# The key-key and query-key products of a chunk as one 256-column product on split operands

**Profile.** The page is one execution under the profiler, slowest core; times in us unless marked ns, Lnnn a source line. Parts: engine busy times, 40 slices in busy tenths (PEclk is TensorE's granted clock), DMA queues, the critical chain, the costliest instruction groups (busy, mean ns, idle before and its releaser), DMA issues.

```text
span 2724.3 us, 50329 instructions
## 1 busy us (share of the span) xinstructions
PE 2699.8 (99%) x19808; PEld 2288.8 (84%) x19808; DVE 1425.8 (52%) x3633; ACT 973.5 (36%) x3158; POOL 397.6 (15%) x238
## 2 busy tenths in 40 slices
PE   7999999999999999999999999999999999999998
PEld 6888888888888888888888888888888888888887
DVE  6677777333366666612236667661224666665012
ACT  4554555432243444421124444442112344444101
POOL 4333343343100100000000101000000010000000
PEclk9999999999999999999999999999999999999999
DMA  7554455687733333355563233325545333333564
GB/s 247 186 189 162 171 182 195 243 286 277 262 125 115 112 127 126 111 197 206 184 218 129 98 124 127 129 98 212 209 177 213 118 113 126 127 112 115 182 229 170
DMA packets 79001, 458.43 MB, mean 168 GB/s; under 512 B 13232, under 2 KB 17456, under 8 KB 31792
## 3 DMA queue, kind: packets, MB, share of 16 engines
q1 hardware_dynamic: 65664, 427.85, 44.0%
q10 hardware_dynamic: 13104, 27.36, 2.9%
HBM read 352.42 MB, written 102.76 MB: 167 GB/s over the span
## 4 chain that ended last, share of the span: by engine, by line
PE 97%; DMA 1%; DVE 0%; issue 0%; POOL 0%; ACT 0%; POOLq 0%; SPq 0%; ACTq 0%; DVEq 0%
PE bank L1302 25%; PE bank L1304 24%; PE bank L1303 24%; PE bank L1447 5%; PE bank L1431 3%; PE bank L1412 2%; PE bank L1400 2%; PE bank L1494 1%; PE bank L1470 1%; PE bank L1552 1%; PE bank L1478 1%; PE bank L1486 1%; PE bank L1543 1%; PE bank L1533 1%; PE bank L1528 1%; PE bank L1549 1%
## 5 line engine op out<-in xcount | busy, mean ns | idle before, releaser
L1302 PE MATMUL bank<-hT_hi,w_sl 128*128 128x512 f32 x2112 | 873.0, 413 | 0.0
L1304 PE MATMUL bank<-hT_hi,w_sl 128*128 128x512 f32 x2112 | 827.6, 392 | 0.0
L1303 PE MATMUL bank<-hT_lo,w_sl 128*128 128x512 f32 x2112 | 825.6, 391 | 0.0
L1304 PEld LDWEIGHTS bank<-hT_hi,w_sl 128*128 128x128 f32 x2112 | 396.8, 188 | 86.9
L1302 PEld LDWEIGHTS bank<-hT_hi,w_sl 128*128 128x128 f32 x2112 | 398.3, 189 | 71.8 <-issue 0.7
L1303 PEld LDWEIGHTS bank<-hT_lo,w_sl 128*128 128x128 f32 x2112 | 398.8, 189 | 65.6 <-issue 0.7
L434 POOL TENSOR_TENSOR w_sl<-w_raw,w_sl 128x1024 fp32r<-128x1024 f32 x90 | 217.4, 2420 | 396.8 <-ACT w_sl L515 386.8
L980 DVE SCALAR_TENSOR_TENSOR area<-zraw,stc,area 128x512 f32<-128x512 f32 x288 | 220.1, 764 | 4.2
L1447 PE MATMUL bank<-area 64*64 64x128 f32 (+3 forms) x3072 | 195.3, 244 | 1.3 <-issue 1.2
L863 DVE TENSOR_SCALAR area<-bank 128x128 f32<-128x128 f32 (+1 forms) x328 | 103.6, 316 | 163.9 <-PE bank L1447 121.7
L1447 PEld LDWEIGHTS bank<-area 64*64 64x64 f32 x3072 | 147.1, 135 | 1.8 <-issue 1.6
(11 more groups left out here) (225 smaller groups left out, 4636.5 us busy)
## 6 DMA issues: line engine op xcount, KB each, us to landing
w_sl<-saved_w SPq DMA_DIRECT2D x270, 1024.0 KB, 4.8
saved_w<-w_sl SPq DMA_DIRECT2D x90, 1024.0 KB, 4.8
w_raw<-in_w_tiles SPq DMA_DIRECT2D x90, 512.0 KB, 5.9
area<-in_x ACTq DMA_DIRECT2D x4, 2048.0 KB, 10.1
area<-in_x ACTq DMA_DIRECT2D x14, 512.0 KB, 8.0
out_y<-area ACTq DMA_DIRECT2D x3, 2048.0 KB, 8.2
bias_sb<-in_bias ACTq DMA_DIRECT2D x32, 128.0 KB, 2.2
out_y<-area SPq DMA_DIRECT2D x4, 512.0 KB, 2.7
```

The lines of the kernel that those rows point to most:

```text
L1302: pe.matmul(dst, a_hi, b_hi, start=first, stop=False)
L1303: pe.matmul(dst, a_hi, b_lo, start=False, stop=False)
L1304: return pe.matmul(dst, a_lo, b_hi, start=False, stop=last)
```

**Starting point.**

| what | value |
|---|---|
| measured time | 2725.41 us (median of 3) |
| span of the profiled execution | 2724.3 us |
| TensorE (PE) busy | 2699.8 us, 99% |
| VectorE (DVE) busy | 1425.8 us, 52% |
| ScalarE (ACT) busy | 973.5 us, 36% |
| GpSimd (POOL) busy | 397.6 us, 15% |
| granted TensorE clock | 0.999 of full |
| PE in the chain that ended last | 97% |

**Computes.**

```python
qkv = silu(causal_depthwise_conv(concatenate([qa, ka, va]), conv_w))
qa = l2_normalize(qa); ka = l2_normalize(ka)
...
kb = kc * bc[..., None]
n_mat = where(strict, -einsum('nbhid,nbhjd->nbhij', kb, kc) * decay, 0)   # key-key
t_mat = ...   # inverse of the triangle by repeated squares of n_mat
qk = einsum('nbhid,nbhjd->nbhij', qc, kc) * decay                         # query-key
def step(state, ...):
    v_new = u_i - w_i @ state
    o_i = qg_i @ state + qk_i @ v_new
    state = state * exp(gl_i) + kd_i^T @ v_new
```

**Patch.** Queries and keys of a head are split after their silu into a high half (ScalarE, a copy to float32r) and a low half (GpSimd, a subtraction). The halves are stored in the room of the two branch outputs of that head, `o_hi` and `o_lo`, which now are one tensor with the query (or branch A) at index 0 and the key (or branch B) at index 1. TensorE takes, for each of 4 pairs of chunks, the key half as weights and query and key halves together as 256 moving columns, in three passes. Both products land beside each other in banks 6 and 7. Two semaphores are merged into others, which changes no order of work.

```diff
@@ -121,10 +121,8 @@
 
         hT_hi = sb("hT_hi", [P, KT, TB], F32R)
         hT_lo = sb("hT_lo", [P, KT, TB], F32R)
-        oa_hi = sb("oa_hi", [P, H, TB], F32R)
-        oa_lo = sb("oa_lo", [P, H, TB], F32R)
-        ob_hi = sb("ob_hi", [P, H, TB], F32R)
-        ob_lo = sb("ob_lo", [P, H, TB], F32R)
+        o_hi = sb("o_hi", [P, 2, H, TB], F32R)
+        o_lo = sb("o_lo", [P, 2, H, TB], F32R)
         w_raw = sb("w_raw", [P, 2, TILE])
         ba_w = sb("ba_w", [P, KT, 4 * H], F32R)
         w_sl = sb("w_sl", [P, SLOTS, 2, TILE], F32R)
...
@@ -243,13 +243,17 @@
         def bch(i):
             return bank[i][:, :].rearrange("p (t c) -> p t c", t=NT)
 
+        def key_products(t, i):
+
+            c = t % 2 * 2 * P + i * P
+            return bank[6 + t // 2][:, c:c + P]
+
 
         def pv(b):
             return b[:, 0:NT * CH].rearrange("p (t c) -> p t c", t=NT)
 
         const_in = sem("const_in")
         zeroed = sem("zeroed")
-        const_ready = sem("const_ready")
 
         raw_in = sem("raw_in", 2)
         hi_ready = sem("hi_ready")
...
@@ -454,6 +458,12 @@
                                              g[:, :, h, None].to_broadcast([P, NT, P]), ALU.mult)
                 ins.then_inc(gup_ready, 1)
 
+            def qk_low_part(i, h, n1):
+
+                pool.wait_ge(qk_high, 2 * (n1 - 1) + i + 1)
+                pool.tensor_tensor(o_lo[:, i, h, :], qkv[:, h % 2, i, :], o_hi[:, i, h, :].bitcast(F32),
+                                   ALU.subtract).then_inc(qk_low, 1)
+
             def head(h, n1, last):
 
                 power(rk[:, :], ssk[:, :], NT, ssk_ready, n1, rk_ready)
...
@@ -463,6 +473,9 @@
                     pool.wait_ge(nmx_ready[1], n1)
                     decays(h + 1, n1 + 1)
                 low(2)
+                if not last:
+                    qk_low_part(0, h + 1, n1 + 1)
+                    qk_low_part(1, h + 1, n1 + 1)
                 power(rqo[:, :, :].rearrange("p a t -> p (a t)"), qo[:, :, :].rearrange("p a t -> p (a t)"), 2 * NT,
                       qo_ready, n1, rqo_ready)
                 low(2)
...
@@ -479,6 +492,8 @@
                 decays(0, b * H + 1)
                 if b == 0:
                     low(SLOTS)
+                qk_low_part(0, 0, b * H + 1)
+                qk_low_part(1, 0, b * H + 1)
                 for h in range(H):
                     head(h, b * H + h + 1, h == H - 1)
                 low(GATE_TILES - FILL_GATES - SLOTS - 1)
...
@@ -614,6 +629,11 @@
                     act.activation(zraw[:, i, CONV - 1:], bank[bk][:, :], ACT.Copy).then_inc(z_read[bk], 1)
                     refill(n + i)
 
+                def qk_high_part(i):
+
+                    act.wait_ge(silu_ready[i], n1)
+                    act.activation(o_hi[:, i, h, :], qkv[:, par, i, :], ACT.Copy).then_inc(qk_high, 1)
+
                 def silu_done(k):
 
                     if n1 > 1:
...
@@ -632,6 +652,7 @@
                 yield
                 silu_done(4)
                 conv_exp(1)
+                qk_high_part(0)
                 yield
                 product(n + 3)
                 bk = bank_of(n + 3)
...
@@ -641,8 +662,8 @@
                 act.activation(qbd[DH:P, :, CH:P], zq[DH:P, 0:NT], ACT.Copy, scale=DH ** -0.5)
                 act.activation(qpl[:, :, :], zq[:, NT:NC], ACT.Copy, scale=DH ** -0.5).then_inc(z_read[bk], 1)
                 refill(n + 3)
+                qk_high_part(1)
                 yield
-                act.wait_ge(silu_ready[0], n1)
                 conv_exp(2)
                 yield
                 for i in (3, 4):
...
@@ -1029,7 +1050,7 @@
                 dve.tensor_tensor(ksc[:, :], bj[:, :], sc[:, ETAIL, :], ALU.mult).then_inc(ksc_ready, 1)
                 dve.wait_ge(kk_done, n1)
                 for t in range(NT):
-                    ins = dve.scalar_tensor_tensor(tt[:, t, :], bch(6)[:, t, :], bj[:, t:t + 1], dec_n[:, t, :],
+                    ins = dve.scalar_tensor_tensor(tt[:, t, :], key_products(t, 1), bj[:, t:t + 1], dec_n[:, t, :],
                                                    ALU.mult, ALU.mult)
                 ins.then_inc(f_ready, 1)
                 dve.wait_ge(f_ready, n1)
...
@@ -1041,9 +1062,8 @@
                     output_split(b, hh - 1)
 
                 def attention():
-                    dve.wait_ge(qk_done, n1)
                     for t in range(NT):
-                        ins = dve.scalar_tensor_tensor(attn[:, t, :], bch(7)[:, t, :], bj[:, t:t + 1], dec_u[:, t, :],
+                        ins = dve.scalar_tensor_tensor(attn[:, t, :], key_products(t, 0), bj[:, t:t + 1], dec_u[:, t, :],
                                                        ALU.mult, ALU.mult)
                     ins.then_inc(attn_ready, 1)
                     dve.wait_ge(ssq_ready[0], n1)
...
@@ -1390,7 +1410,8 @@
                 for j in range(FILL_GATES):
                     yield from gemm_steps(USE["gate", b, j], hT_hi, hT_lo)
 
-            def head(b, par, n1, fill):
+            def head(b, h, n1, fill):
+                par = h % 2
                 n4, n5 = ((n1 - 1) * i for i in (NT, LEVELS))
                 q, k, vv = (qkv[:, par, i, :] for i in range(3))
 
...
@@ -1406,11 +1427,12 @@
                           ).then_inc(dec_done, 1)
                 transposes(1, k)
                 transposes(0, q)
-                for dst, src, done in ((bch(6), k, kk_done), (bch(7), q, qk_done)):
-                    for t in range(NT):
-                        c = slice(t * P, (t + 1) * P)
-                        ins = pe.matmul(dst[:, t, :], k[:, c], src[:, c], start=True, stop=True)
-                    ins.then_inc(done, 1)
+                pe.wait_ge(qk_low, 2 * n1)
+                for t in range(NT):
+                    c = slice(t * P, (t + 1) * P)
+                    products = bank[6 + t // 2][:, t % 2 * 2 * P:(t % 2 + 1) * 2 * P]
+                    ins = split_mm(products, o_hi[:, 1, h, c], o_lo[:, 1, h, c], o_hi[:, :, h, c], o_lo[:, :, h, c], True, True)
+                ins.then_inc(kk_done, 1)
                 after(pe, ot_read, n1 - 1)
                 transposes(2, vv)
                 fill(7)
```

More of the change, by code:

```diff
@@ L184, in build_program @@
         rden = sb("rden", [P, NT])
+        oa_hi, ob_hi = o_hi[:, 0], o_hi[:, 1]
+        oa_lo, ob_lo = o_lo[:, 0], o_lo[:, 1]
         qkv = area1[:, 0:6 * TB].rearrange("p (r i t) -> p r i t", r=2, i=3)
@@ L262, in build_program @@
         x_landed = sem("x_landed", NT)
-        fw_in = sem("fw_in")
         x_ssq = sem("x_ssq")
@@ L301, in build_program @@
         dec_done = sem("dec_done")
+        qk_high = sem("qk_high")
+        qk_low = sem("qk_low")
         kk_done = sem("kk_done")
-        qk_done = sem("qk_done")
         ssq_ready = sem("ssq_ready", 2)
@@ L561, in _ @@
             act.wait_ge(zeroed, 5)
-            act.activation(nea[:, :], db[:, 0, :], ACT.Exp).then_inc(const_ready, 1)
-            act.dma_start(fw[:, :], final_w).then_inc(fw_in, 16)
+            act.activation(nea[:, :], db[:, 0, :], ACT.Exp).then_inc(zeroed, 1)
+            act.dma_start(fw[:, :], final_w).then_inc(const_in, 16)
             def prologue(b):
@@ L907, in _ @@
                 h_low(0, k + 1)
-            dve.wait_ge(const_ready, 1)
+            dve.wait_ge(zeroed, 6)
             dve.tensor_scalar(nea[:, :], nea[:, :], -1.0, None, ALU.mult).then_inc(dve_init, 1)
@@ L1253, in final @@
                                                  ).then_inc(row_final, 1)
-                    dve.wait_ge(fw_in, 16)
+                    dve.wait_ge(const_in, 16 * 5)
                     dve.wait_ge(tile_done, USE["out", b, NT - 1] + 1)
@@ L1601, in fill @@
                             next(gen, None)
-                    head(b, h % 2, b * H + h + 1, fill)
+                    head(b, h, b * H + h + 1, fill)
                 for j in range(FILL_GATES, GATE_TILES):
```

**After the run.** Slower: a run takes 1.0% more time than it did.

The changed kernel took 2753.70 us (median of 4 runs, 2748.91 to 2754.57) against 2724.84 us before, a ratio of 1.0104 with a 95% interval of 1.0092 to 1.0116. It is slower by about 29 us, where 13 us less were forecast. One of the four executions of the kernel before took 5456 us; the ratio leaves it out, and the other three took 2723.99 to 2725.41 us. The profiled execution, the fastest of the four, has a span of 2747.1 us, 22.8 more than the profiled one of before, and the readings of the trace explain those 22.8.

What follows compares the result with a forecast made beforehand. TensorE was taken to bound the kernel; 0.42 us saved in each of 32 head steps made 13.4 us, with no wait from the added ScalarE and GpSimd work, giving 2712 us, range 2707 to 2722.

Steps and rivals of the forecast that it cites:

- TensorE bounds the kernel: Where the change acts, as everywhere: TensorE is busy 99% of the span and makes up 97% of the chain that ended last.
- the new products save time on it: Per head step, 12 matmuls of 256 columns take 1.36 us against 1.78 for 16 records: 0.42 less, 13.4 in all.
- ScalarE's two copies, counted at nothing: Two added ScalarE copies of about 0.63 us per head step, from which no wait of TensorE was expected.
- weight loads might not hide behind 256 columns: In the new products, each matmul takes its load's 188 ns: 2.28 us a step, 0.5 more, kernel 2741 us.
- GpSimd, idle for 14.27 us before the last power: Two subtractions of about 1.2 us per head step fit GpSimd's idle gap before the step's last power; no wait expected.
- a delay of a microsecond: In the first block, where GpSimd also has the weights, the last power may come this late, still ahead of TensorE's transposes.
- work off TensorE costs nothing unless it waits: Throughout the kernel, work on the other engines costs only if TensorE comes to wait for it.

**Why the prediction was wrong.**

The forecast was 2712 us, 13 us faster; the kernel took 2753.7, 29 us slower, though within 2% as was held likely. The kernel works through 32 head steps, 8 in each of 4 blocks.

- **That TensorE bounds the kernel, and that the new products save time on it: right, but the size was off.** The forecast took 1.36 us for a step's products against 1.78. The trace has 1.51 us: matmuls of 256 columns start 0.12 us apart, not 0.114, and the first 0.20 ahead of the next. With 0.08 us saved just ahead of them, a step gains 0.35 to 0.36 us at its start in the later blocks, not 0.42. Of that, 0.13 to 0.2 us is lost again in most steps in the state loop, later in the step, and that too comes from GpSimd's subtractions: with the low halves left out that loop takes as long as before. The net was 4 us over the 24 steps of the later blocks. The 8 steps of the first block, counted with 0.42 us each as well, gained next to nothing at their start even with the low halves left out (8.44 to 8.45 us to the first matrix in six of them, against 8.48): TensorE then waits a little for VectorE's scaling. And ScalarE's two copies, counted at nothing, lengthen the state loop in the first seven steps by 0.34 to 0.43 us; with the first block left without them it takes as long as before.
- **That weight loads might not hide behind 256 columns, the strongest way to a slower kernel: it did not happen.** The kernel became slower by another way.
- **That GpSimd, idle for 14.27 us before the last power that it computes in a head step, has room for the two subtractions, so that nothing waits: this step failed.** The row came from the second block. In the first, GpSimd also makes the low halves of the weights, and its wait ahead of that power is 0.6 to 1.6 us. There the two subtractions stand ahead of the power and push it back by 2 us. The forecast saw a delay of a microsecond and held it against TensorE's next transposes only, which do have the room. But VectorE takes the next head's convolution behind that power, ScalarE the weights' high halves behind the convolution, GpSimd their low halves behind those, and the next step's first power, which scales the keys, comes last. TensorE waits for it 2.0 us in each of steps 1 to 7 (14.3 us in all), and in the very first step 6.1 us for the subtractions themselves, which stand behind three weight tiles in GpSimd's order.
- **What the forecast had no term for: the clock.** Behind four of the seven waits TensorE ran for a while at half clock (its projections start 0.43 us apart instead of 0.23), and each time the stretch behind took 1.5 to 1.6 us more; behind the wait of 6.1 us the clock stood at half as well. With the old products kept and all halves made it happened behind none of seven nearly equal waits (1.9 us), and with the power put ahead of the subtractions behind six of seven, so nearly the same waits cost more or less from one kernel to the next. That this also makes the spread of 5 us among the runs of the changed kernel is likely (the granted clock was 0.995 in the fastest and 0.994 in the other three), but no run isolated it.
- **That work off TensorE costs nothing unless it waits: right as a rule, and incomplete.** GpSimd's work also holds VectorE. With the power put ahead of the subtractions the kernel took 2756.3 us, no better, since two VectorE operations behind the power then took 1.23 and 1.75 us instead of 0.16 and 0.69, beside the subtractions, and the waits at the first matrix stayed (14.2 us in all).

The main cause is the two subtractions of query and key on GpSimd, 2.5 us a head step, in the first block, where GpSimd stands in the loop that makes the weights. With the low halves left out the kernel took 2717.9 us; with split and products from the second block on, 2718.2; with the same subtractions on VectorE 2720.4, against 2753.7 as changed. The kernel before took 2723.7 to 2724.8 beside them. The new products in themselves cost nothing: with the old ones kept and all halves made it took 2751.7 us, with the same waits. How much of a single step's 2 us is GpSimd's queue and how much is VectorE held can't be told apart, since both end at the same instant there (246.16 and 246.18 us in one step). The kernel with the power ahead of the subtractions shows that the hold on VectorE is enough by itself; that the queue would be is not shown, as no run took the hold away and left the queue.

**What to carry to other kernels.**

Read the slack of a helper engine in the stage where it is busiest, not in a quiet one: here the same program runs four times, and only in its first pass does GpSimd also feed the weights. Follow a delayed result through every engine that takes work behind it in order, up to the next step, and not only to the consumer on the critical engine. And before work goes to GpSimd, look at what VectorE has to do at that moment: 2.5 us there held VectorE up by about 2 us, while the same subtractions on VectorE took 1.3 us.

**What the runs showed of the hardware.**

- VectorE operations on 4 elements a partition that take 0.16 us took 1.12 and 1.22 us while GpSimd ran a subtraction from SBUF, each ending with one of the subtractions; a 128x512 one took 1.75 instead of 0.69. An operation of two SBUF tensors and a scalar (`fo`) is held in the same way, 1.23 us instead of 0.16.
- Waits of TensorE of about 2 us were followed by a stretch at half clock in four of seven cases in one kernel, in six of seven in two others, and in none of seven in a fourth, where the waits were nearly as long (1.9 us). Such a stretch cost about 1.6 us, nearly as much as the wait.
- Split matmuls of 256 columns start 0.12 us apart, each with a 128x128 weight load of its own; those of 512 columns start 0.23 us apart.
